# Gate and up products of a feed-forward block by seven block products instead of eight, with the activations in DRAM between two phases

## The chip, the cores and the metric

One core of one Trainium2 chip. TensorE (PE; its weight loads are PEld) multiplies, VectorE (DVE), ScalarE (ACT) and GpSimd (POOL) work on tiles in SBUF and PSUM, SyncE (SP) issues the DMAs. The metric is device time in microseconds; a program's time is the median of its runs.

## What is computed

One hybrid block over a sequence of 2048 positions and width 1024, in float32: normalise, project in, two convolutional and recurrent groups of heads, project out, add; then a feed-forward part, add, and a last norm. The feed-forward part is what matters here:

```python
D_FF = ((8 * D_MODEL + 3 * 256 - 1) // (3 * 256)) * 256
...
        x = x + jnp.einsum('bse,ed->bsd', y, w_out[l])

        h = rmsnorm(x, norm_ffn[l])
        f = jax.nn.silu(jnp.einsum('bsd,df->bsf', h, w_gate[l])) * jnp.einsum('bsd,df->bsf', h, w_up[l])
        x = x + jnp.einsum('bsf,fd->bsd', f, w_down[l])
    return rmsnorm(x, norm_final)
```

D_MODEL is 1024 and D_FF 2816: 22 blocks of 128 columns.

## The kernel before

**Float32 in three products.** Every operand of a matmul is split into a rounded part (`_hi`, a cast on ScalarE) and the rest (`_lo`, a subtraction on GpSimd or VectorE). `product` (L1328) then issues three matmuls for each chunk of 128 along the contraction: hi by hi, hi by lo, lo by hi, with the sum in a PSUM bank of 128x512.

**Halves.** The sequence is two halves of 1024 rows; a half is two tiles of 512. The first part of the kernel (projection in, convolutions, scan, norms) ends in the **row loop** (L1517): 16 rows of 128 positions, each the output projection (48 matmuls of 512 columns), the add to the residual (`add_row`, L1182 on VectorE), the square and root of the norm (L1004, L1005 on ScalarE), the scaling (L1259 on VectorE) and, one row later, eight transposes into the feed-forward's operand h2 (`turn_h2`, L1481 on PE; `h2_hi`, L977 on ScalarE; `h2_lo`, L1241 on VectorE). Rows of half 1 stay in SBUF as h2_hi and h2_lo, those of half 0 go to DRAM (`store_h2`).

**Feed-forward.** `HALVES = (1, 0)`: half 1 first, from SBUF; then half 0, whose h2 parts are loaded back. A half is 11 iterations (`iteration`, L1556). An iteration takes two blocks of 128 feed-forward columns: for each a `pair` (L1339), which is gate and up for both tiles, 2 tiles x 2 matrices x 8 chunks x 3 = 96 matmuls; then 96 down matmuls over these two blocks (L1561 to L1575), whose results VectorE adds to x2 in SBUF (`down_sum`, L1298).

```python
            def iteration(h, i, first=False):
                for b in range(2):
                    pe.wait_ge(s_wlo, Q0 + 2 * FI * h + b + 1 + 2 * i)
...
                pe.wait_ge(s_wdlo, FI * h + 1 + i)
                for t0 in range(0, TPH, 2):
```

Beside PE, an iteration has on ScalarE the casts of the next weights (`ffn_hi` L958, `down_hi` L964), the Silu and the cast of the hidden activations (`gate_and_hidden`, L1012 to L1027); on VectorE the product and the low part of the hidden activations (`hidden`, L1280 and L1283) and the 16 sums of down; on GpSimd the low parts of the weights (`split_ffn` L678, `split_down` L674, 128x2048 each). SP loads the weights one iteration ahead (`load_ffn`). After a half, `final_row` (L1307 to L1310) norms each row into `hn`, and SP stores it.

**What sets the order.** Each engine runs its own list, written out by hand; semaphores tie them. In the loops the waits compare with registers. SP's list is one queue: a DMA that waits there holds back those behind it. The order of PE at the end of the row loop is set by `TURN_LAST` (the last two `turn_h2`, inside the first `pair`).

## Time and profile before

| | us |
|---|---|
| median of 3 runs (2119.1 to 2123.15) | 2119.61 |
| the profiled execution | 2121.55 |
| its span | 2119.8 |
| busy: PE, DVE, ACT, POOL | 2056.3, 927.3, 659.5, 674.2 |

The DMAs move 172.42 MB. The busy time of PE adds up intervals in which a matmul is under way; matmuls are pipelined, so the time of one in a group is longer than the distance from one to the next. Times in the timeline count from the start of the span; the profiled execution's own time is 1.75 us longer than the span. The column PEclk is the clock granted to TensorE as a share of full speed.

### The profile page before, as it was taken

How to read it: one execution, taken by the hardware profiler on the slowest of the kernel's cores; microseconds unless marked ns; L12 is line 12 of the kernel's file. 1: busy time of each engine (PE TensorE's matmuls, PEld its weight loads, DVE VectorE, ACT ScalarE, POOL GpSimd, SP SyncE). 2: the span in 40 equal slices, each digit the busy share in tenths (PEclk: the TensorE clock that was granted, in tenths of full speed). 3: DMA queues.
4: the chain of work that ended last, by engine and by line, in shares of the span. 5: the costliest groups of instructions: out<-in, count | busy, mean ns of one | idle time of the engine just before them, and what ended most of it. 6: DMA issues, size and time to landing. Idle time of an engine off the chain costs nothing.

```text
span 2119.8 us, 22397 instructions
## 1 busy us (share of the span) xinstructions
PE 2056.3 (97%) x9130; PEld 1698.7 (80%) x9130; DVE 927.3 (44%) x1068; ACT 659.5 (31%) x792; POOL 674.2 (32%) x233
## 2 busy tenths in 40 slices
PE   6999999969999999999999999999999999999997
PEld 5887787847888888888888888888888888888886
DVE  5999899987644221222212222142222122221224
ACT  5466765664533111111121111231111111112112
POOL 2576559764523221212122121212212121211210
PEclk9999999979999999999999999999999999999999
DMA  5223232167853121111212121481211111121101
GB/s 157 58 79 101 80 99 61 59 208 246 250 170 95 44 60 40 44 55 40 59 40 59 40 59 40 139 277 40 59 40 58 41 41 58 40 59 40 40 0 79
DMA packets 189111, 172.42 MB, mean 81 GB/s; under 512 B 5854, under 2 KB 161502, under 8 KB 189066
## 3 DMA queue, kind: packets, MB, share of 16 engines
q1 hardware_dynamic: 189066, 171.81, 26.1%
q8 instruction: 29, 0.48, 0.1%
q14 instruction: 16, 0.13, 0.0%
HBM read 138.24 MB, written 33.55 MB: 81 GB/s over the span
## 4 chain that ended last, share of the span: by engine, by line
PE 90%; DVE 4%; POOL 2%; ACT 1%; issue 1%; DMA 1%; SPq 1%; DVEq 0%; POOLq 0%; ACTq 0%
PE ps L1334 26%; PE ps L1335 26%; PE ps L1336 26%; PE acc L1336 4%; PE acc L1335 4%; PE acc L1334 4%; DVE acc L1223 1%; PE ps L1359 1%; DVE wo_lo L1162 1%; PE ps L1490 1%; POOL w_lo L546 1%; DMA ny<-y_scr 0%; DVE cv L1151 0%; DVE nrs L1132 0%; DVE hn L1310 0%
## 5 line engine op out<-in xcount | busy, mean ns | idle before, releaser
L1334 PE MATMUL ps<-h_hi,wf_hi 128*128 128x512 f32 x1408 | 548.7, 390 | 0.0
L1336 PE MATMUL ps<-h_hi,wf_lo 128*128 128x512 f32 x1408 | 548.5, 390 | 0.0
L1335 PE MATMUL ps<-h_lo,wf_hi 128*128 128x512 f32 x1408 | 548.4, 390 | 0.0
L678 POOL TENSOR_TENSOR wf_lo<-w_raw,wf_hi 128x2048 fp32r<-128x2048 f32 x44 | 202.7, 4606 | 757.8 <-ACT wf_hi L958 757.8
L1280 DVE TENSOR_TENSOR act_gate<-act_gate,ps 128x512 f32<-128x512 f32 x88 | 60.5, 687 | 788.4 <-PE ps L1336 788.4
L1336 PEld LDWEIGHTS ps<-h_hi,wf_lo 128*128 128x128 f32 x1408 | 264.5, 188 | 54.6
L1334 PEld LDWEIGHTS ps<-h_hi,wf_hi 128*128 128x128 f32 x1408 | 264.5, 188 | 54.6
L1335 PEld LDWEIGHTS ps<-h_lo,wf_hi 128*128 128x128 f32 x1408 | 264.5, 188 | 54.6
L1223 DVE SCALAR_TENSOR_TENSOR acc<-glu,par,acc 128x1024 f32<-128x1024 f32 x232 | 299.0, 1289 | 7.2
L1025 ACT CAST f_hi<-act_gate 128x512 fp32r<-128x512 f32 x88 | 54.6, 620 | 495.8 <-DVE act_gate L1280 495.8
L674 POOL TENSOR_TENSOR wd_lo<-wd_raw,wd_hi 128x2048 fp32r<-128x2048 f32 x22 | 101.2, 4602 | 336.1 <-ACT wd_hi L964 336.1
L1334 PE MATMUL ps<-h_hi,w_hi 128*128 128x512 f32 x512 | 203.7, 398 | 4.2 <-POOL w_lo L546 2.6
L1298 DVE TENSOR_TENSOR x<-x,acc 128x512 f32<-128x512 f32 x176 | 120.1, 688 | 196.2 <-PE acc L1336 196.2
L1335 PE MATMUL ps<-h_lo,w_hi 128*128 128x512 f32 x512 | 201.3, 393 | 0.0
L1336 PE MATMUL ps<-h_hi,w_lo 128*128 128x512 f32 x512 | 201.1, 393 | 0.0
L964 ACT CAST wd_hi<-wd_raw 128x2048 fp32r<-128x2048 f32 x22 | 42.1, 1914 | 370.7 <-PE ps L1336 370.7
L1335 PE MATMUL ps<-wd_lo,f_hi 128*128 128x512 f32 x352 | 137.2, 390 | 0.0
L1334 PE MATMUL ps<-wd_hi,f_hi 128*128 128x512 f32 x352 | 137.1, 390 | 0.0
L1336 PE MATMUL acc<-wd_hi,f_lo 128*128 128x512 f32 x352 | 137.1, 390 | 0.0
L1336 PE MATMUL ps<-wd_hi,f_lo 128*128 128x512 f32 x352 | 137.1, 389 | 0.0
L1334 PE MATMUL acc<-wd_hi,f_hi 128*128 128x512 f32 x352 | 137.1, 389 | 0.0
L1335 PE MATMUL acc<-wd_lo,f_hi 128*128 128x512 f32 x352 | 137.0, 389 | 0.0
(170 smaller groups left out, 2745.0 us busy)
## 6 DMA issues: line engine op xcount, KB each, us to landing
w_raw<-in_w_gate SPq DMA_DIRECT2D x44, 512.0 KB, 4.1
w_raw<-in_w_up SPq DMA_DIRECT2D x44, 512.0 KB, 5.2
wd_raw<-in_w_down SPq DMA_DIRECT2D x22, 1024.0 KB, 4.8
w_raw<-in_w_in SPq DMA_DIRECT2D x32, 512.0 KB, 5.3
xt<-in_x SPq DMA_DIRECT2D x16, 512.0 KB, 3.8
x<-in_x SPq DMA_DIRECT2D x16, 512.0 KB, 6.6
out_block<-hn SPq DMA_DIRECT2D x16, 512.0 KB, 2.8
d_scr<-dst SPq DMA_DIRECT2D x8, 512.0 KB, 6.0
```

The costliest lines, as they stand in the source:

```text
L546: g.tensor_tensor(w_lo[q % 2][:, :, :, :], w_raw[q % 2][:, :, :, :], f32(w_hi[q % 2][:, :, :, :]), ALU.subtract).then_inc(s_wlo, 1)
L674: g.tensor_tensor(wd_lo[:, :, :], wd_raw[:, :, :], f32(wd_hi[:, :, :]), ALU.subtract).then_inc(s_wdlo, 1)
L678: g.tensor_tensor(wf_lo[b][:, :, :, :], w_raw[b][:, :, :, :], f32(wf_hi[b][:, :, :, :]), ALU.subtract).then_inc(s_wlo, 1)
L964: a.copy(wd_hi[:, :, :], wd_raw[:, :, :]).then_inc(s_wdhi, 1)
L1025: a.copy(f_hi[b][:, st * TILE:(st + 1) * TILE], act_gate[n][:, :]).then_inc(s_fhi, 1)
L1162: ins = v.scalar_tensor_tensor(out=wo_lo[:, k], in0=w_raw[q % 2][:, e].rearrange("p k c -> p (k c)"), scalar=w_out_gain(k), in1=f32(wo_hi[ ...
L1223: ins = v.scalar_tensor_tensor(out=into[:, :], in0=t[:, k:k + HALF], scalar=col(j, R_DW + k), in1=acc[:, :], op0=ALU.mult, op1=ALU.add)
L1280: v.tensor_tensor(act_gate[n][:, :], act_gate[n][:, :], ps[2 * st + 1], ALU.mult).then_inc(s_free[2 * st + 1], 1)
L1298: v.tensor_tensor(x2[:, t, dh * TILE:(dh + 1) * TILE], x2[:, t, dh * TILE:(dh + 1) * TILE], ps[4 + bank], ALU.add).then_inc(s_outf[bank], 1)
L1334: pe.matmul(bank, lhs[0](c), rhs[0](c), start=first, stop=False)
L1335: pe.matmul(bank, lhs[0](c), rhs[1](c), start=False, stop=False)
L1336: mm = pe.matmul(bank, lhs[1](c), rhs[0](c), start=False, stop=last)
```

## The change

**Gate and up.** For one matrix (gate or up, 256 columns: "matrix block") and one half (1024 positions), the product is a product of 2x2 blocks: the contraction in two halves of 512, the positions in two tiles of 512 (quarters A11, A12, A21, A22 of the activations), the columns in two of 128. Before, this is eight block products (two columns x two tiles x two halves of the contraction). Now it is seven, by the scheme of Strassen in Winograd's form, each of 4 chunks x 3 = 12 matmuls (`matrix_product`). The operands are sums and differences of the quarters, seven in all for a half (`a_raw`, `a_hi`, `a_lo`), and of the weights' blocks (`m_raw` holds four blocks, three of them used as they are in `b_hi`, `b_lo`; four sums `t_sum`, split into `t_hi`, `t_lo`). Products 0, 1 and 2 clear their PSUM bank, products 3 to 6 add to what a bank holds. PE takes a matrix as products 1, 2, 3, 4, 5, then 0 of the next matrix, then 6 (`two_matrices`). ScalarE copies the results of 0, 2 and 3 from PSUM (`copy_y`, `copy_p5`, `copy_u2`), VectorE adds them to 1, 5 and 4 (`sum11`, `sum22`, `sum12`); these three quarters of gate get a Silu on ScalarE and are multiplied by those of up on GpSimd (`hidden`); for the fourth, `silu21` and `hidden21` read PSUM. VectorE makes the four weight sums (`weight_sum`), ScalarE casts 1536 and 2048 columns for a matrix (`raw_hi`, `sums_hi`), GpSimd makes the low parts (`raw_lo`, `sums_lo`).

**Two phases.** Half 0 goes first. The hidden activations (`gt`) are stored to `f_scr` in DRAM, four quarters per step (`store_f`). When all 2 x 11 steps of gate and up are done, a second phase runs 22 steps of down (`down`): f and w_down are loaded, cast (`chunks_hi`) and split on GpSimd; 96 matmuls; 16 sums on VectorE into x2, which is loaded from DRAM before. Down has eight PSUM banks instead of four. Rows are normed in place and stored from x2.

**Operands of the halves.** In the row loop h2 is no longer split: ScalarE copies it (`h2_copy`), SP stores it to `h2_scr`, x2 rows to `x2_scr`. At row 11 (the end of SP's list for row 10) four quarters of half 0, 1 MB each, and the first matrix are loaded; VectorE makes four sums of 128x2048 after rows 12 and 13. ScalarE casts and GpSimd and VectorE split the seven operands around the first matrix. For half 1 GpSimd makes the sums of quarters during iterations 1 to 4, 128 columns of the contraction at a time (`quad_sums`), to DRAM; at the change of halves each of the seven operands is loaded when its last product is done (`s_pr[n]`), cast, and split on VectorE.

```diff
+                if w == LOAD_AT:
+
+                    for n in range(2):
+                        sp_.wait_ge(s_h2st[n], 16 * TPH // 2)
+                    sp_.wait_ge(s_out[3], TPH)
+                    for n, a in ((0, "A12"), (1, "A11"), (6, "A22"), (5, "A21")):
+                        sp_.dma_start(a_raw[n][:, :, :], quarter(0, a)).then_inc(s_a0, 16)
+                    load_matrix(0)
...
+            def store_f(h, i, at_step):
+
+                step = FI * h + at_step
+                for n, (c, st, done) in enumerate(((0, 0, (s_fm, 3 * step + 1)), (1, 0, (s_fm, 3 * step + 2)),
+                                                   (1, 1, (s_fm, 3 * step + 3)), (0, 1, (s_f21, step + 1)))):
+                    cols = slice(st * TILE, (st + 1) * TILE)
+                    sp_.wait_ge(*done)
+                    sp_.dma_start(f_scr[h, i, :, c, cols].rearrange("a p s -> (a p) s") if not isinstance(i, int)
+                                  else f_scr[h, i, :, c, cols], gt[:, c, cols]).then_inc(s_fst[n], 16)
...
+                    next_matrices(h, FI - 1, FI - 1)
+                    sp_.wait_ge(s_qst, 64 * len(QUADS))
+                    for n in range(7):
+                        sp_.wait_ge(s_pr[n], MH)
+                        source = {0: quarter(1, "A12"), 1: quarter(1, "A11"), 6: quarter(1, "A22")}.get(n)
+                        sp_.dma_start(a_raw[n][:, :, :], hs_scr[n - 2] if source is None else source
+                                      ).then_inc(s_ald[n], 16)
...
+                store_f(h, FI - 1, FI - 1)
...
+            def up_block(m, i, last=False):
+                if not last:
+                    raw_lo(m + 1, 0)
+                hidden(m, i, 0)
+                if not last:
+                    sums_lo(m + 1, 0)
+                hidden(m, i, 1)
+                hidden(m, i, 2)
+
+            raw_lo(0, 0)
+            pool.wait_ge(s_sum0, 4)
+            a_low(0)
+            a_low(1)
+            sums_lo(0, 0)
+            for h in range(NH):
+                first = MH * h
+                for i in range(QUADS[-1] + 1 if h == 0 else 0):
+                    gate_block(first + 2 * i)
+                    if h == 0 and i == 0:
+                        a_low(6)
...
+            def gate_block(m, i, first=False, starts=None):
+
+                if not first:
+                    act.wait_ge(s_pr[6], m)
+                if starts == 0:
+                    a_high(4)
+                    h2_copy(NT - 2)
+                if starts == 1:
+                    second_a_high(3)
+                    second_a_high(4)
+                raw_hi(m + 1, 1, i + 1)
+                silu(i, 0)
+                if starts is None:
+                    sums_hi(m + 1, 1)
+                copy_p5(m, i, 0, first)
+                if starts == 0:
+                    a_high(5)
+                if starts == 1:
+                    second_a_high(5)
+                copy_u2(m, i, 0, first)
+                if starts == 0:
+                    h2_copy(NT - 1)
+                    a_high(6)
+                if starts is not None:
+                    sums_hi(m + 1, 1)
+                silu(i, 1)
+                silu(i, 2)
+                if starts == 1:
+                    second_a_high(6)
+                copy_y(m + 1, i, 1)
+
+            def up_block(m, i, first=False, ends=None):
+
+                silu21(i, first)
+                if ends != 1:
+                    raw_hi(m + 1, 0, i + 2)
+                    sums_hi(m + 1, 0)
+                copy_p5(m, i, 1)
+                if ends == 0:
+                    second_a_high(0)
+                copy_u2(m, i, 1)
+                if ends == 0:
+                    second_a_high(1)
+                    second_a_high(2)
+                if ends == 1:
+                    chunks_hi(0, 0, 1, (s_pr[0], MATS), (s_pr[1], MATS))
+                else:
+                    copy_y(m + 1, i + 1, 0)
+
+            def chunks_hi(j, n, count, f_free, wd_free):
+
+                act.wait_ge(s_fld[n], 16 * count)
+                act.wait_ge(*f_free)
+                a.copy(f_hi[n][:, :, :], f_raw[n][:, :, :]).then_inc(s_fhi, 1)
...
+                in0, in1 = ((raw[:, 3], raw[:, 1]), (raw[:, 2], raw[:, 3]), (raw[:, 2], t[:, 0]),
+                            (raw[:, 0], t[:, 1]))[n]
+                v.tensor_tensor(into, in0, in1, ALU.subtract).then_inc(s_t, 1)
...
+            def matrix_block(m, i, b, first=False, count=None, last=False, early=(), late=()):
+
+                if first and not b:
+                    sum11(m, i, b, first)
+                    for n in early:
+                        a_low(0, n)
+                    for n in range(2):
+                        dve.wait_ge(s_x2st[n], 16 * NT // 2)
+                    for n in range(4):
+                        weight_sum(m + 1, 1 - b, n, count)
+                else:
+                    dve.wait_ge(s_pr[6], m)
+                    if not last:
+                        weight_sum(m + 1, 1 - b, 0, count)
+                        weight_sum(m + 1, 1 - b, 1)
+                    if not b:
+                        hidden21(i - 1)
+                    if not last:
+                        weight_sum(m + 1, 1 - b, 2)
+                    sum11(m, i, b, first)
+                    if not last:
+                        weight_sum(m + 1, 1 - b, 3)
+                    for n in early:
+                        a_low(1, n)
+                sum12(m, i, b, first)
+                sum22(m, i, b, first)
+                for n in late:
+                    a_low(1, n)
...
+            BANKS = [[ps[4], ps[5], ps[0], ps[5], ps[0], ps[5], ps[5]], [ps[4], ps[1], ps[0], ps[1], ps[0], ps[1], ps[1]]]
+
+            def matrix_product(n, m, i, b, new_half=None, first=False):
+
+                if new_half is not None:
+                    if (new_half, n) in A_LO_POOL:
+                        pe.wait_ge(s_alo_pool, A_LO_POOL[new_half, n])
+                    else:
+                        pe.wait_ge(s_alo_dve, A_LO_DVE[new_half, n])
+                if n == 0:
+                    pe.wait_ge(s_mlo, 2 * m + 1)
+                    if not (first and b == 0):
+                        pe.wait_ge(s_copy, copied(m - 1, "y"))
+                elif n == 1:
+                    if not first:
+                        pe.wait_ge(s_f21 if b else s_silu, i if b else 4 * i)
+                elif n == 2:
+                    pe.wait_ge(s_mlo, 2 * m + 2)
+                    if not (first and b == 0):
+                        pe.wait_ge(s_c, summed_quarter(m - 1, "12"))
+                else:
+                    pe.wait_ge(*((s_c, summed_quarter(m, "11")), (s_copy, copied(m, "p5")),
+                                 (s_copy, copied(m, "u2")), (s_c, summed_quarter(m, "22")))[n - 3])
+                whi, wlo = ((b_hi, b_lo, n), (b_hi, b_lo, n), (t_hi, t_lo, 0), (t_hi, t_lo, 1), (b_hi, b_lo, 2),
+                            (t_hi, t_lo, 2), (t_hi, t_lo, 3))[n][:2]
+                c = (0, 1, 0, 1, 2, 2, 3)[n]
+                product(BANKS[b][n], (lambda k: whi[b][:, c, k], lambda k: wlo[b][:, c, k]),
+                        (lambda k: a_hi[n][:, k], lambda k: a_lo[n][:, k]), range(KH), start=n < 3, more=n >= 3
+                        ).then_inc(s_pr[n], 1)
+
+            def two_matrices(m, i, new_half=None, first=False, last=False, next_half=None, between=None):
+
                 for b in range(2):
-                    pe.wait_ge(s_wlo, Q0 + 2 * FI * h + b + 1 + 2 * i)
-                    if first and b == 0:
-                        pair(wf_hi[b], wf_lo[b], h2_hi, h2_lo, PPAIRS, last_tiles, last_rows)
-                    else:
-                        pair(wf_hi[b], wf_lo[b], h2_hi, h2_lo, PPAIRS + 2 * FI * h + b + 2 * i)
-                pe.wait_ge(s_wdlo, FI * h + 1 + i)
+                    for n in range(1, 6):
+                        if between and not b:
+                            between(n)
+                        matrix_product(n, m + b, i, b, None if b else new_half, first)
+                    if b == 0:
+                        matrix_product(0, m + 1, i, 1, None, first)
...
+            def down(j, n, first=False):
+
+                pe.wait_ge(s_flo, j + 1)
+                pe.wait_ge(s_wdlo, j + 1)
```

**ScalarE where the row loop ends.** Before, from the norm of row 15 to the feed-forward's loop (`wf_hi`, `wd_hi` weights; `h_hi` here is h2):

```order
L1004 ACTIVATE junk,ssq<-x_115 128x1024 [waits out_bank_read3]
L1005 ACTIVATE rstd<-ssq,eps 128x1 [waits act_step]
L958 CAST wf_hi_54<-w_raw_80 128x2048 [waits w_loaded1,out_bank_done3]
L977 CAST h_hi<-ps 128x4x128 [waits turned0]
L977 CAST h_hi<-ps 128x4x128 [waits turned1]
L964 CAST wd_hi<-wd_raw 128x2048 [waits w_down_loaded]
```

Now, from behind the norm of row 15 (`a_raw_62` to `a_raw_66` are operands 2 to 6, `a_hi_` their rounded parts, `t_sum_84` and `t_hi_80` the sums of matrix 0, `t_hi_81` of matrix 1, `h2t` the copies of rows 14 and 15; h2's two pieces of a row are two copies):

```order
L1166 CAST a_hi_69<-a_raw_62 128x2048 [waits out_bank_done3,first_half_sums]
L1176 CAST t_hi_80<-t_sum_84 128x2048 [waits weight_sums]
L1166 CAST a_hi_70<-a_raw_63 128x2048
L1237 COPY y2s<-acc 128x512 [waits product_done0]
L1166 CAST a_hi_71<-a_raw_64 128x2048
L1156 COPY h2t_137<-ps 128x512 [waits turned0,h2_stored0]
...
L1171 CAST b_hi_77<-m_raw_75 128x1536 [waits matrix_loaded1]
...
L1221 ACTIVATE gt<-gt 128x512 [waits quarter_summed]
L1245 COPY p5s<-ps 128x512 [waits product_done2]
L1166 CAST a_hi_72<-a_raw_65 128x2048
...
L1166 CAST a_hi_73<-a_raw_66 128x2048
L1176 CAST t_hi_81<-t_sum_85 128x2048 [waits weight_sums]
```

Two casts of 2048 columns and one row of h2 stood behind that norm; now there are seven casts of 2048, one of 1536, the copies and a Silu, and the sums of matrix 1 come after the last operand.

**GpSimd at the same place.** Before, after the last two parts of y, the first weights (`wf_lo`) and w_down:

```order
L646 TENSOR_TENSOR y_lo_101<-y_raw_93,y_hi_97 128x1024 [waits y_hi_ready]
L646 TENSOR_TENSOR y_lo_102<-y_raw_94,y_hi_98 128x1024 [waits y_hi_ready]
L678 TENSOR_TENSOR wf_lo_55<-w_raw_79,wf_hi_53 128x2048 [waits w_hi_ready]
L678 TENSOR_TENSOR wf_lo_56<-w_raw_80,wf_hi_54 128x2048 [waits w_hi_ready]
L674 TENSOR_TENSOR wd_lo<-wd_raw,wd_hi 128x2048 [waits wd_hi_ready]
```

Now (`b_lo_78` and `t_lo_82` are matrix 0, `b_lo_79` and `t_lo_83` matrix 1, `a_lo_53`, `a_lo_54`, `a_lo_59` operands 0, 1 and 6):

```order
L809 TENSOR_TENSOR b_lo_78<-m_raw_74,b_hi_76 128x1536 [waits matrix_hi_ready]
L820 TENSOR_TENSOR a_lo_53<-a_raw_60,a_hi_67 128x2048 [waits a_hi_ready,first_half_sums]
L820 TENSOR_TENSOR a_lo_54<-a_raw_61,a_hi_68 128x2048 [waits a_hi_ready]
L815 TENSOR_TENSOR t_lo_82<-t_sum_84,t_hi_80 128x2048 [waits matrix_hi_ready]
L809 TENSOR_TENSOR b_lo_79<-m_raw_75,b_hi_77 128x1536 [waits matrix_hi_ready]
L815 TENSOR_TENSOR t_lo_83<-t_sum_85,t_hi_81 128x2048 [waits matrix_hi_ready]
L820 TENSOR_TENSOR a_lo_59<-a_raw_66,a_hi_73 128x2048 [waits a_hi_ready]
```

Operands 0, 1 and 6 are split here, operand 6 behind both parts of matrix 1; operands 2 to 5 are VectorE's.

**VectorE in the loop.** Before, the hidden activations of an iteration (`act_gate` holds Silu of gate, `ps` up), ahead of the sums of down:

```order
L1280 TENSOR_TENSOR act_gate_104<-act_gate_104,ps 128x512 [waits pair_done1,pair_free0]
...
L1283 TENSOR_TENSOR f_lo_61<-act_gate_104,f_hi_59 128x512 [waits f_hi_ready]
L1280 TENSOR_TENSOR act_gate_105<-act_gate_105,ps 128x512 [waits pair_done3,pair_free2]
...
L1283 TENSOR_TENSOR f_lo_61<-act_gate_105,f_hi_59 128x512 [waits f_hi_ready]
...
L1280 TENSOR_TENSOR act_gate_106<-act_gate_106,ps 128x512 [waits pair_done1,pair_free0]
...
L1283 TENSOR_TENSOR f_lo_62<-act_gate_106,f_hi_60 128x512 [waits f_hi_ready]
```

Now, the work beside an up matrix (`m_raw_74` and `t_sum_84` belong to the next gate matrix, `ps` and `acc` are PSUM):

```order
L1571 TENSOR_TENSOR t_sum_84<-m_raw_74 128x512 [waits matrix_loaded0]
L1571 TENSOR_TENSOR t_sum_84<-m_raw_74 128x512
...
L1571 TENSOR_TENSOR t_sum_84<-m_raw_74,t_sum_84 128x512 [waits weight_sums]
...
L1605 TENSOR_TENSOR y2s<-y2s,ps 128x512 [waits psum_copied]
...
L1571 TENSOR_TENSOR t_sum_84<-m_raw_74,t_sum_84 128x512 [waits weight_sums]
...
L1612 TENSOR_TENSOR u2s<-u2s,ps 128x512 [waits psum_copied]
...
L1619 TENSOR_TENSOR p5s<-p5s,ps 128x512 [waits psum_copied]
```

The products of Silu and up have gone to GpSimd but for one quarter in four; four weight sums and three sums of a copy and a bank stand in their place, one weight sum between two of the others.

## Rows read from the trace of the kernel before

**Rows 1.** The page, part 1: busy us, share of the span, instructions.

```profile
PE 2056.3 (97%) x9130; PEld 1698.7 (80%) x9130; DVE 927.3 (44%) x1068; ACT 659.5 (31%) x792; POOL 674.2 (32%) x233
```

**Rows 2.** The page, part 4: the chain that ended last, by engine.

```profile
PE 90%; DVE 4%; POOL 2%; ACT 1%; issue 1%; DMA 1%; SPq 1%; DVEq 0%; POOLq 0%; ACTq 0%
```

**Rows 3.** Windows; PE, PEld, DVE, ACT, POOL busy (x count), PEclk, DMA share, GB/s.

```profile
800.00:1300.00 500.00, 500.00 (x2208) 414.35 (x2207) 121.89 (x178) 91.11 (x94) 105.90 (x23) 1.00 0.17 48
```

**Rows 4.** Groups by line and form: busy us, mean ns | idle before.

```profile
L1334 PE MATMUL ps<-h_hi,wf_hi 128*128 128x512 f32 x1408 | 548.7, 390 | 0.0
...
L678 POOL TENSOR_TENSOR wf_lo<-w_raw,wf_hi 128x2048 fp32r<-128x2048 f32 x44 | 202.7, 4606 | 757.8 <-ACT wf_hi L958 757.8
...
L1336 PE MATMUL acc<-wd_hi,f_lo 128*128 128x512 f32 x352 | 137.1, 390 | 0.0
...
L1283 DVE TENSOR_TENSOR f_lo<-act_gate,f_hi 128x512 fp32r<-128x512 f32 x88 | 60.9, 693 | 61.9 <-ACT f_hi L1025 61.9
...
L958 ACT CAST wf_hi<-w_raw 128x2048 fp32r<-128x2048 f32 x44 | 83.9, 1906 | 3.7 <-PE ps L1336 3.5 <-DMA w_raw<-in_w_up 0.2
...
L1025 ACT CAST f_hi<-act_gate 128x512 fp32r<-128x512 f32 x88 | 54.6, 620 | 495.8 <-DVE act_gate L1280 495.8
...
L565 POOL TENSOR_TENSOR glu<-glu,sg 128x512 f32<-128x512 f32 x16 | 19.6, 1225 | 32.3 <-ACT sg L775 32.3
...
L1134 DVE TENSOR_TENSOR nd<-nd,nrs 128x2048 f32<-128x2048 f32 x4 | 10.2, 2542 | 0.1
...
L1126 DVE TENSOR_TENSOR nd<-nd,ps 128x2048 f32<-128x2048 f32 x2 | 4.6, 2284 | 2.1 <-PE ps L1385 2.1
```

**Rows 5.** Timeline where the row loop ends (start us, us): PE, DVE, ACT.

```profile
669.11 0.39 PE L1336 MATMUL ps<-wo_hi,y_lo 128*128 128x512 f32 x1
670.88 1.06 PE L1490 MATMUL ps<-ident,hn 128*128 128x128 f32 x8 [1.38 <-issue]
671.70 0.48 PE L1334 MATMUL ps<-h_hi,wf_hi 128*128 128x512 f32 x1
...
669.54 0.75 DVE L1182 SCALAR_TENSOR_TENSOR x<-ps,rms,x 128x512 f32<-128x512 f32 x1 [1.97 <-PE ps L1336]
...
672.50 1.07 ACT L1004 ACTIVATE junk<-x 128x1024 bf16<-128x1024 f32 x1
...
674.22 1.29 DVE L1259 SCALAR_TENSOR_TENSOR hn<-x,rstd,g_row 128x1024 f32<-128x1024 f32 x1
```

**Rows 6.** Timeline of one PE wait, and the windows around it (columns of rows 3).

```profile
466.96 0.80 PE L1334 MATMUL ps<-wo_hi,y_hi 128*128 128x512 f32 x1 [7.23 <-DVE wo_lo L1162]
...
462.00:464.00 2.00, 0.00 (x0) 0.00 (x0) 1.96 (x3) 2.00 (x2) 1.72 (x1) 0.59 1.03 340
...
470.00:472.00 2.00, 2.00 (x6) 1.52 (x6) 1.97 (x2) 0.00 (x0) 1.92 (x2) 0.50 0.00 0
472.00:474.00 2.00, 2.00 (x9) 1.61 (x8) 1.93 (x4) 0.00 (x0) 0.84 (x1) 0.85 0.00 0
474.00:476.00 2.00, 2.00 (x15) 1.75 (x13) 2.00 (x4) 0.56 (x1) 0.00 (x0) 1.00 0.00 0
```

**Rows 7.** DMA issues: count, KB each, median us to landing.

```profile
wd_raw<-in_w_down SPq DMA_DIRECT2D x22, 1024.0 KB, 4.8
...
h_lo<-hlo_scr SPq DMA_DIRECT2D x2, 2048.0 KB, 14.2
```

**Rows 8.** Timeline of VectorE and GpSimd, 299 to 340 us.

```profile
299.03 10.55 DVE L1223 SCALAR_TENSOR_TENSOR acc<-glu,par,acc 128x1024 f32<-128x1024 f32 x8
...
312.39 19.84 DVE L1223 SCALAR_TENSOR_TENSOR acc<-glu,par,acc 128x1024 f32<-128x1024 f32 x15
...
320.86 4.62 POOL L546 TENSOR_TENSOR w_lo<-w_raw,w_hi 128x2048 fp32r<-128x2048 f32 x1
```

**Rows 9.** Timeline of the last PE instruction and a late VectorE one.

```profile
2108.64 0.39 PE L1336 MATMUL ps<-wd_hi,f_lo 128*128 128x512 f32 x1
...
2113.90 1.28 DVE L1310 SCALAR_TENSOR_TENSOR hn<-x,rstd,gfin 128x1024 f32<-128x1024 f32 x1 [1.29 <-DMA out_block<-hn]
```

More of the change, by code:

```diff
@@ L1029, in _ @@
[L1029 to L1045 removed]
+                    row_std(w)
@@ L1048, in _ @@
+            with act.Fori((FI + 1) // 2, FI) as i:
+                for n in range(2):
+                    chunk_step(2 * i + n, n, i + 1)
+            for t in range(TPH):
+                final_row(1, t)
         @block.vector
@@ L1173, in add_row @@
                 dve.wait_ge(s_xr[w % 4], 16 * (w // 4 + 1))
[L1174 removed]
+                line = row[w % 4]
                 for group in range(2):
@@ L1327, in _, with product @@
         def _(pe):
-            def product(bank, lhs, rhs, chunks, start=True, stop=True, before=None):
+            def product(bank, lhs, rhs, chunks, start=True, stop=True, before=None, more=False):
                 for n, c in enumerate(chunks):
```

675 lines of the change are left out of this document (437 added, 238 removed).

## The prediction

> **What bounds the kernel now.** Read three views in this order. Busy time of the engines says TensorE has 97% of the span and the next engine under half [rows 1]. The chain of waits says the same of the end: 90% of it is PE [rows 2]. The busy time by stretch then shows where: in the feed-forward PE is busy without a gap at granted clock 1.00, 2208 matmuls in 500 us, so 0.2265 us from one to the next, while VectorE has 122 of those 500 us, ScalarE 91 and GpSimd 106 [rows 3]. The 390 ns of one matmul in the groups [rows 4] is a latency that overlaps the next; the price is the spacing, 0.2266 us, since 6336 of them fill the stretch from 671.7 to 2108.9 but for one 0.9 us turn [rows 5, 9]. So here a matmul less is time less, as long as no gap opens.
>
> **What it removes.** Before: 11 iterations x 2 halves x 2 blocks x 2 tiles x 2 matrices x 8 chunks x 3 = 4224 gate and up matmuls (the three groups of 1408, one of them in [rows 4]). Now: 44 matrix blocks x 7 products x 4 chunks x 3 = 3696, of the same 128x512 form. 528 fewer x 0.2266 = **-119.6**. The 2112 down matmuls stay.
>
> **What it adds inside the loop, beside PE.** A product is 12 x 0.2266 = 2.72 us, a matrix 19.03. Count t from the start of product 1; PE runs 1, 2, 3, 4, 5, then 0 of the next matrix, then 6. VectorE per matrix: four weight sums and three quarter sums of 128x512 at 0.69 [rows 4], half a product more: some 5.2 us. ScalarE: casts of 1536 and 2048 columns (1.4 and 1.9), three copies and two Silu at 0.6: about 6.4. GpSimd: subtractions of 1536 and 2048 (3.5 and 4.6) and 1.5 products at 1.2: about 9.9. None is near 19. What matters is order, so follow the two shortest slacks.
> - Product 3 goes into the bank of product 1 and waits until VectorE has read it. VectorE starts at product 6's end: two weight sums, the hidden product, a third sum, done at 3.0; product 1 is out at 2.9; the quarter sum ends at 3.8; product 3 is due at 5.44. Slack 1.6.
> - Product 4 waits for ScalarE's copy of product 2. ScalarE first casts the sums (1.9 us), which wait for the fourth weight sum at 4.5: 6.5, then the copy: 7.1; product 4 is due at 8.16. Slack 1.0.
> Products 5 and 6 have 1.8; weights are ready some 8 us ahead; a raw matrix has 16 us to land, wd_raw of the same 1 MB took 4.8 [rows 7]; stores of f go out on SP after the loads and land before their tile is rewritten. So I cost the loop at nothing. Its bounds: nothing, to 0.5 us a matrix (22 us), if the 1.0 is used up by waits that the rows don't show.
>
> **What it adds at the seams, where PE does wait.**
> - *Row loop.* At row 11 SP queues 4 MB of activations and 1 MB of weights ahead of the y rows for row 13. 4 MB took 14.2 us in the reload of before [rows 7], so 5 MB take 17.7, and with the y load about 21; a row is 48 x 0.2266 + 0.9 = 11.8, two are 23.6, less a cast and a subtraction of 1024 columns (half of 1.9 and 4.6). About **+2** (0 to 8). The four sums of halves (2.3 each) fall into VectorE's free time of rows 12 and 13.
> - *First matrix.* Take T = 669.5, the row loop's end [rows 5]. Before, PE went on after 1.4 us of waiting. Now a chain must run: last add 670.3, ScalarE's square and root 671.9, VectorE's reciprocal and scaling 673.4, four weight sums 676.3, cast 678.3, GpSimd's subtraction 683.0 (4.6). Products 0 and 1 end at 675.9, so product 2 waits 7.2. The second: ScalarE casts operands 3 and 4, copies row 14, casts matrix 1, and after product 2 operand 5 (about 690); VectorE splits it (692.7) and only then makes matrix 1's sums (695.6); cast 697.6; GpSimd splits these sums (702.3) and then operand 6 (706.9), because it stands behind them. Product 6 was due at 699.3: 7.7 more. With the clock (below) 18.6, less the 1.4 of before: **+17.2**.
> - *Change of halves.* Each of seven operands can be loaded only when its last product is done, then cast (1.9) and split on VectorE (2.4, between 2.3 and 2.5 [rows 4]). At the first matrix of half 1 the quarter sum waits for the last f store, which SP issues behind the seventh load: about 6.8. Then sum 7.5, weight sum 8.2, operand 3 at 10.6; product 3 was due at 5.44: 5.2. Operand 6 comes 3.3 late. With the clock **+9.8** (4 to 16).
> - *Phase two.* GpSimd makes its last hidden product at 15.8 of the last matrix, then splits f and w_down, 4.6 each: 25.0. PE ended at 16.3: 8.8, with the clock **+10.8**. From then on a step is 96 matmuls, 21.8 us, against 9.2 on GpSimd, 11 on VectorE and 2 MB on the queues: hidden, and so is the last-row work of half 0, since eight banks let PE run 10.9 us ahead.
> - *End.* Rows are scaled in place, so the wait of 1.3 us for an out store goes [rows 9]: **-1.3**. Late next are VectorE's four scalings.
>
> **The clock.** PE stood idle from 459.7 to 467.0; the granted clock fell to 0.5 (1.2 GHz of the two levels) inside that gap, stayed there when PE went on, and was back at 1.00 (2.4 GHz) at about 473 [rows 6]: six us at half speed, three lost. So I add 1.3 to 2 to each of the four gaps above 5 us (about 7 in all, contained in the sums); bounds 0 and 14.
>
> **Sum.** -119.6 + 2 + 17.2 + 9.8 + 10.8 - 1.3 = -81.1. The profiled execution took 2121.55 (span 2119.8), which gives 2040.5; it lies 1.9 above the median of the three runs, 2119.61, so as a median **2038**. With the row loop, the halves and the clock at their ends: 2023 to 2057.
>
> **Rivals.**
> 1. *The slack of the loop is used up.* ScalarE's copy comes 0.5 to 1 us late in every matrix: 44 x that, +22 to +44, 2060 to 2082. For it: 1.0 us is all there is, and every wait in the loop compares registers. Against: the loop of before had as many waits and 2208 matmuls show no gap [rows 3].
> 2. *The seams are dearer.* Each gap costs a longer half-speed stretch and the halves' stores land later: 30 us more, 2068.
> 3. *VectorE's weight sums stand behind GpSimd.* This is the slower case. If a VectorE instruction with both inputs in SBUF could not run while GpSimd reads SBUF, the third weight sum of a gate matrix would wait for the 3.5 us split until 5.3, product 3 would come 1.3 late and product 4 another 0.5; in an up matrix the fourth sum would stand behind that split and a hidden product until 7.05, product 4 2.2 late. 4.0 for two matrices, 88 for 44, more than the 81 won: 2126. It decides from 1.85 us per matrix on. Against: the taps have two SBUF inputs; eight of them took 10.55 us, 1.32 each, with GpSimd mostly idle, and fifteen took 19.84, 1.32 each, while GpSimd ran a 4.62 us subtraction in their midst, itself no longer than its mean of 4.6 [rows 8, 4]. The Trainium skill, "SBUF — State Buffer", section "Who interferes with whom", says that of these two the one that starts second blocks fully until the first ends; by that rule this rival would be the forecast. The rows speak against it for this pair of engines, and I go by them.
> 4. *It does not do what it says:* a product that adds to a bank without clearing it is spaced wider. At 0.25 instead of 0.2266 3696 matmuls cost 86 us more, about 2125. The down matmuls of before, five of six of which add to a filled bank, speak against it: same 390 ns [rows 4], same spacing.
>
> **Chances.** Forecast 0.70, rival 1 0.17, rival 2 0.08, rival 3 0.03, rival 4 0.02. The forecast with its ends and the near part of rivals 1 and 2 give 2022 to 2068 for 8 in 10. Measurement can tell 0.2%, 4.2 us, from no change: faster 0.95, the same 0.01, slower 0.04 (rivals 3 and 4 with little left between).
>
> **What would show it.** In the changed profile: about 8602 matmuls; in a stretch inside either half of phase one some 4.41 matmuls per us at clock 1.00 with no idle PE (else rival 1, and the waits then name ScalarE's copy); PE waits of 7 to 8 us twice near 676 and 700, 5 and 3 at the change of halves, 9 at phase two, each with the clock at 0.5 behind it. VectorE's 128x512 sums at 0.69 under GpSimd's splits (else rival 3). I am wrong if the loop's spacing exceeds 0.235, or if the seams together cost less than 25 or more than 60 us.

## The result and the profile after

The changed kernel takes 2107.24 us (median of 4 runs, 2105.9 to 2108.78), the kernel before beside it 2121.26 (2119.1 to 2123.15): a ratio of 0.9935, 95% interval 0.9923 to 0.9947. So it is faster, by 14 us where 81 were forecast; 2107 lies far above the range. The profiled execution took 2107.95, its span 2106.2.

The page answers to [rows 1, 2]:

```profile
PE 1975.9 (94%) x8602; PEld 1606.7 (76%) x8602; DVE 1155.1 (55%) x1205; ACT 783.4 (37%) x896; POOL 1063.9 (51%) x384
...
PE 72%; DVE 11%; issue 8%; POOL 4%; ACT 2%; DMA 2%; SPq 1%; DVEq 0%; ACTq 0%; POOLq 0%
```

528 matmuls are gone, as forecast, and PE's busy time fell by 80 us; but PE no longer fills the span (94% instead of 97%), and of the chain that ended last DVE now holds 11% instead of 4%. A stretch inside half 1 (columns as in [rows 3]):

```profile
1250.00:1500.00 250.00, 240.21 (x1035) 192.39 (x1034) 92.23 (x93) 77.69 (x88) 126.16 (x44) 1.00 0.27 83
```

1035 matmuls in 250 us are 0.2416 us from one to the next, at clock 1.00. In the kernel before it was 0.2265 [rows 3]. PE now waits inside the loop. The waits of PE, summed by what ended them (us in total, times, longest), say for what:

```profile
PE acc L1716 <- DVE gt L1605: 23.2, 20, 2.1
PE ps L1716 <- ACT p5s L1245: 10.1, 19, 0.5
```

The first is product 3 of a gate matrix, the second product 4 of an up matrix: the two products with the shortest slacks (product 4 of a gate matrix is 0.14 us late, less than this view counts). The timeline of one iteration (start us, us, engine, line) shows what is late there. A gate matrix from 1407.9, an up matrix from 1428.5:

```profile
1407.89 1.29 DVE L1571 TENSOR_TENSOR t_sum<-m_raw 128x512 f32<-128x512 f32 x2 [4.76 <-PE ps L1718]
1409.10 0.68 DVE L1627 TENSOR_TENSOR gt<-gt,ps 128x512 f32<-128x512 f32 x1
1409.70 3.78 DVE L1571 TENSOR_TENSOR t_sum<-m_raw,t_sum 128x512 f32<-128x512 f32 x1
1413.40 0.67 DVE L1605 TENSOR_TENSOR gt<-y2s,acc 128x512 f32<-128x512 f32 x1
...
1429.80 0.69 DVE L1571 TENSOR_TENSOR t_sum<-m_raw,t_sum 128x512 f32<-128x512 f32 x1
1431.19 0.69 DVE L1605 TENSOR_TENSOR y2s<-y2s,ps 128x512 f32<-128x512 f32 x1 [0.70 <-PE ps L1718]
1431.80 2.76 DVE L1571 TENSOR_TENSOR t_sum<-m_raw,t_sum 128x512 f32<-128x512 f32 x1
...
1409.43 3.50 POOL L809 TENSOR_TENSOR b_lo<-m_raw,b_hi 128x1536 fp32r<-128x1536 f32 x1 [4.85 <-ACT b_hi L1171]
...
1430.50 3.51 POOL L809 TENSOR_TENSOR b_lo<-m_raw,b_hi 128x1536 fp32r<-128x1536 f32 x1 [9.18 <-ACT b_hi L1171]
1433.96 1.75 POOL L829 TENSOR_TENSOR gt<-gt,y2s 128x512 f32<-128x512 f32 x1
...
1414.13 0.50 PE L1716 MATMUL acc<-a_hi,t_hi 128*128 128x512 f32 x1 [0.94 <-DVE gt L1605]
...
1437.03 0.50 PE L1716 MATMUL ps<-a_hi,b_hi 128*128 128x512 f32 x1 [0.54 <-ACT p5s L1245]
```

In the gate matrix GpSimd starts its subtraction of 128x1536 at 1409.43. VectorE's third weight sum starts at 1409.70 and takes 3.78 us instead of 0.69; it ends 0.55 after GpSimd's instruction (1409.43 + 3.50 = 1412.93). Behind it the quarter sum (L1605) is late, and PE waits for that at product 3. In the up matrix the third sum (1429.80) is through before GpSimd starts; the quarter sum, whose second input `ps` is in PSUM, takes 0.69 while GpSimd works; the fourth sum, both inputs in SBUF, takes 2.76 and again ends 0.55 after GpSimd's subtraction (1434.01). Now GpSimd is held in turn: its product (L829) takes 1.75 us where the next one, of the same size, takes 1.28. No idle time shows on VectorE: the blocked time stands inside the instruction. So the groups tell it by a mean that is too long for the shape:

```profile
L1571 DVE TENSOR_TENSOR t_sum<-m_raw,t_sum 128x512 f32<-128x512 f32 x88 | 163.4, 1857 | 0.9
...
L1605 DVE TENSOR_TENSOR y2s<-y2s,ps 128x512 f32<-128x512 f32 x22 | 15.1, 688 | 22.9 <-PE ps L1718 22.9
```

Same engine, operation and size: 1857 ns with both inputs in SBUF, 688 with one in PSUM. Over the whole trace, 50 of the 176 weight sums began while GpSimd was at work, and all 50 took longer than 0.8 us; none of the other 126 did. Of the 154 sums with one input in PSUM (L1605 to L1627) 69 began while GpSimd was at work, and none took longer. An iteration takes 40.45 us (from one L1627 on VectorE to the next) where its two matrices of 84 matmuls, 0.2266 us apart, take 38.07.

**The other waits of PE**, at the seams:

```profile
638.42 0.79 PE L1716 MATMUL ps<-wo_hi,y_hi 128*128 128x512 f32 x1 [3.76 <-POOL y_lo L781]
...
675.28 0.39 PE L1718 MATMUL ps<-wo_hi,y_lo 128*128 128x512 f32 x1
...
688.87 0.77 PE L1716 MATMUL ps<-a_hi,t_hi 128*128 128x512 f32 x1 [6.83 <-POOL t_lo L815]
...
712.84 0.79 PE L1716 MATMUL acc<-a_hi,t_hi 128*128 128x512 f32 x1 [6.36 <-POOL a_lo L820]
...
1163.43 0.79 PE L1716 MATMUL acc<-a_hi,t_hi 128*128 128x512 f32 x1 [6.65 <-DVE a_lo L1547]
...
1180.24 0.80 PE L1716 MATMUL acc<-a_hi,t_hi 128*128 128x512 f32 x1 [2.85 <-DVE a_lo L1547]
...
1614.91 0.77 PE L1716 MATMUL ps<-wd_hi,f_hi 128*128 128x512 f32 x1 [7.41 <-POOL wd_lo L879]
...
2096.44 0.39 PE L1718 MATMUL ps<-wd_hi,f_lo 128*128 128x512 f32 x1
```

Each of these six is followed by a stretch at half speed, as [rows 6] had it, which cost 2.5 to 3.0 us; for the second one:

```profile
686.00:688.00 2.00, 0.00 (x0) 0.00 (x0) 2.00 (x1) 2.00 (x2) 2.00 (x1) 0.50 0.00 0
...
690.00:692.00 2.00, 2.00 (x7) 1.52 (x6) 2.00 (x3) 1.97 (x3) 1.42 (x1) 0.50 0.84 239
```

**The balance.** From the row loop's end (last matmul 669.11 before, 675.28 now) to PE's last (2108.64 and 2096.44) PE needed 1439.5 us before and 1421.2 now. Against the terms of the prediction:

| term | forecast | measured |
|---|---|---|
| matmuls | -119.6 | -119.6 |
| row loop | +2 | +6.2 (675.28 less 669.11) |
| first matrix | +17.2 | about +18 (6.8 and 6.4 of waiting, some 3 behind each at half speed, less 1.4) |
| change of halves | +9.8 | about +18 (6.65 and 2.85, two short waits, some 3 behind each long one at half speed) |
| phase two | +10.8 | about +11 (7.4, a wait of 0.8, half speed) |
| loop | 0 | **about +54** (what is left: 1421.2 - 1439.5 = -18.3 is all but the row loop and the end) |
| end | -1.3 | -1.4 |

The sum is -13.6, the difference of the spans. The 54 can be counted: nine periods in half 1 are 21.4 us longer than nine times 38.07, nine in half 0 28.6 (up to 42.9 for one, in the iterations that sum quarters for half 1), and the rest lies in the iterations at the seams. Some of it is the clock: behind the sums of quarters PE waits 2.08 or 2.09 us before product 3, four times, and after two of these waits (786.08 and 912.23, not 828.99 and 870.59) the clock fell and cost 1.7 us more. The windows behind the first and the second of them:

```profile
788.00:790.00 2.00, 2.00 (x6) 1.62 (x5) 0.00 (x0) 1.05 (x2) 1.36 (x1) 0.50 1.08 281
...
830.00:832.00 2.00, 2.00 (x9) 1.31 (x7) 0.00 (x0) 1.96 (x2) 0.44 (x1) 1.00 1.00 294
```

### The profile page after: what moved, and what is told of

The parts are those of the page before. It is cut to its first block, busy times and chain, and to the rows that moved or that the text cites. A ratio compares the mean times of both kernels' runs of the same rounds, so it can differ in the third digit from the quotient of the medians.

```text
span 2106.2 us, 23378 instructions
## 1 busy us (share of the span) xinstructions
PE 1975.9 (94%) x8602; PEld 1606.7 (76%) x8602; DVE 1155.1 (55%) x1205; ACT 783.4 (37%) x896; POOL 1063.9 (51%) x384
## 4 chain that ended last, share of the span: by engine, by line
PE 72%; DVE 11%; issue 8%; POOL 4%; ACT 2%; DMA 2%; SPq 1%; DVEq 0%; ACTq 0%; POOLq 0%
PE ps L1716 17%; PE ps L1718 17%; PE ps L1717 17%; PE acc L1716 7%; PE acc L1718 6%; PE acc L1717 6%; DVE t_sum L1571 5%; DVE acc L1532 1%; DVE x L1694 1%; DVE x L1685 1%; PE ps L1741 1%; DVE wo_lo L1471 1%; POOL t_lo L815 1%; DVE gt L1605 1%; ACT p5s L1245 1%
## 5 line engine op out<-in xcount | busy, mean ns | idle before, releaser
L809 POOL TENSOR_TENSOR b_lo<-m_raw,b_hi 128x1536 fp32r<-128x1536 f32 x44 | 155.8, 3542 | 280.5 <-ACT b_hi L1171 280.5
L815 POOL TENSOR_TENSOR t_lo<-t_sum,t_hi 128x2048 fp32r<-128x2048 f32 x44 | 202.5, 4603 | 121.7 <-ACT t_hi L1176 121.7
L1685 DVE TENSOR_TENSOR x<-x,ps 128x512 f32<-128x512 f32 x264 | 179.5, 686 | 118.5 <-PE ps L1718 105.8
L876 POOL TENSOR_TENSOR f_lo<-f_raw,f_hi 128x2048 fp32r<-128x2048 f32 x22 | 102.3, 4648 | 255.2 <-ACT f_hi L1312 255.2
L1716 PE MATMUL ps<-a_hi,t_hi 128*128 128x512 f32 x440 | 172.5, 392 | 8.0 <-POOL t_lo L815 6.8
L1717 PE MATMUL ps<-a_lo,t_hi 128*128 128x512 f32 x440 | 172.2, 391 | 0.0
L1718 PE MATMUL ps<-a_hi,t_lo 128*128 128x512 f32 x440 | 172.1, 391 | 0.0
L1571 DVE TENSOR_TENSOR t_sum<-m_raw,t_sum 128x512 f32<-128x512 f32 x88 | 163.4, 1857 | 0.9
L1716 PE MATMUL acc<-a_hi,t_hi 128*128 128x512 f32 x264 | 109.7, 416 | 39.0 <-DVE gt L1605 23.2
L1716 PE MATMUL ps<-wo_hi,y_hi 128*128 128x512 f32 x256 | 107.8, 421 | 13.7 <-DVE wo_lo L1471 9.9
```

Source lines behind the costliest of these rows:

```text
L809: g.tensor_tensor(b_lo[b][:, :, :, :], m_raw[b][:, 0:3], f32(b_hi[b][:, :, :, :]), ALU.subtract).then_inc(s_mlo, 1)
L815: g.tensor_tensor(t_lo[b][:, :, :, :], t_sum[b][:, :, :, :], f32(t_hi[b][:, :, :, :]), ALU.subtract).then_inc(s_mlo, 1)
L876: g.tensor_tensor(f_lo[n][:, :, :], f_raw[n][:, :, :], f32(f_hi[n][:, :, :]), ALU.subtract).then_inc(s_flo, 1)
L1571: v.tensor_tensor(into, in0, in1, ALU.subtract).then_inc(s_t, 1)
L1685: v.tensor_tensor(x2[h][t][:, cols], x2[h][t][:, cols], ps[DOWN[bank]], ALU.add).then_inc(s_downf, 1)
L1716: pe.matmul(bank, lhs[0](c), rhs[0](c), start=first, stop=False, skip_group_check=more)
```

## Experiments

Two theories of the loop. **A:** a VectorE instruction with both inputs in SBUF and a GpSimd instruction exclude each other; the one that starts second waits for the other's end (every GpSimd instruction of the loop reads SBUF, so no run tells whether one that only writes would do the same). **B:** the order of the loop is too tight by itself (rival 1). Each kernel was timed beside the kernel before, which took 2122.18 with the first four and 2121.22 with the second four.

### GpSimd held back

```diff
-            def raw_lo(m, b):
...
+            def raw_lo(m, b, held=True):
...
+                if held:
+                    pool.wait_ge(s_t, 4 * m + 4)
                 pool.wait_ge(s_mhi, 2 * m + 1)
```

> GpSimd's low part of the next matrix waits until VectorE has made that matrix's four weight sums (in the loop; not in the first two matrices of a half); nothing else moves, no work is added or left out. Theory A (a VectorE instruction with both inputs in SBUF and a GpSimd instruction exclude each other): the third sum of a gate matrix falls from 3.78 to 0.69 us, the fourth of an up matrix from 2.76 to 0.69, the waits of 0.94 and 0.54 us before products 3 and 4 go, an iteration of two matrices takes 38.1 us instead of 40.45; 20 iterations x 2.4 = 48, so about 2059 (2050 to 2068). Theory B (the order of the loop has no slack, whatever GpSimd does): the waits move from VectorE's sum to ScalarE's copy, an iteration stays above 39.5, 2090 or more. Holding GpSimd back could also make it late for product 0 of the next matrix (its low part would be done 8 us into a matrix, and is due at 13.6): not expected.

Measured: 2051.68, ratio 0.967 (0.9653 to 0.9686), so 56 us less by one wait on GpSimd, inside the range expected. The same window, and the groups of the sums and of GpSimd's subtraction:

```profile
1250.00:1500.00 250.00, 250.00 (x1105) 207.01 (x1104) 65.78 (x101) 82.83 (x94) 127.30 (x44) 1.00 0.28 85
```

```profile
L811 POOL TENSOR_TENSOR b_lo<-m_raw,b_hi 128x1536 fp32r<-128x1536 f32 x44 | 154.3, 3508 | 358.3 <-DVE t_sum L1576 352.2 <-ACT b_hi L1176 6.1
...
L1576 DVE TENSOR_TENSOR t_sum<-m_raw,t_sum 128x512 f32<-128x512 f32 x88 | 60.4, 686 | 0.9
```

1105 matmuls in 250 us, no wait; the sums take 686 ns, a regular iteration 38.08. GpSimd now idles 358 us before that subtraction instead of 280, and in the loop PE waits for nothing. Theory B is out: the order as written had slack enough. It does not yet say that it is the inputs' place that counts.

The wait has a price at the end of half 0. GpSimd's subtraction of 128x2048 comes later there and meets VectorE's splits of two operands of half 1, which take 2.74 and 6.71 us (4.53 and 2.28 in the changed kernel, 2.29 without GpSimd beside them). PE's wait at product 6 of the last matrix of half 0 grows from 0.34 to 2.62.

### The same work at the same time, one input in PSUM

VectorE writes sums one and three also to a free PSUM bank; three and four read it there. GpSimd is not held back.

```diff
-                in0, in1 = ((raw[:, 3], raw[:, 1]), (raw[:, 2], raw[:, 3]), (raw[:, 2], t[:, 0]),
-                            (raw[:, 0], t[:, 1]))[n]
+                in0, in1 = ((raw[:, 3], raw[:, 1]), (raw[:, 2], raw[:, 3]), (raw[:, 2], z[0]), (raw[:, 0], z[1]))[n]
+                if n in (0, 2):
+                    v.tensor_tensor(z[n // 2], in0, in1, ALU.subtract).then_inc(s_tp, 1)
                 v.tensor_tensor(into, in0, in1, ALU.subtract).then_inc(s_t, 1)
```

> Undoes nothing in the order: VectorE writes the first and the third weight sum twice, to SBUF as before and to a free PSUM bank, and the third and fourth sum read their second input from there; so these have one input in SBUF, while GpSimd runs at the same time as before. Costs VectorE two more instructions of 0.69 us a matrix. Theory A: third and fourth sums take 0.69 us although GpSimd runs beside them; sums are done 1.4 us later than without any collision, so the copy before product 4 is 0.3 to 0.4 us late per matrix, an iteration takes 38.1 to 39.0 instead of 40.45, about 2065 to 2085. Theory C (GpSimd and VectorE collide because they work on the same tiles of weights, or VectorE is slowed by anything that GpSimd does): the sums stay at 2.8 to 3.8 us, and the time is 2107 or more.

Measured: 2077.59, 0.9795 (0.9778 to 0.9811). The timeline, first of a regular iteration, then of one in which GpSimd still sums quarters:

```profile
1311.79 3.73 POOL L810 TENSOR_TENSOR b_lo<-m_raw,b_hi 128x1536 fp32r<-128x1536 f32 x1 [4.85 <-ACT b_hi L1172]
...
1312.66 0.69 DVE L1575 TENSOR_TENSOR ps<-m_raw,ps 128x512 f32<-128x512 f32 x1
1313.26 0.68 DVE L1576 TENSOR_TENSOR t_sum<-m_raw,ps 128x512 f32<-128x512 f32 x1
...
1314.46 0.68 DVE L1576 TENSOR_TENSOR t_sum<-m_raw,ps 128x512 f32<-128x512 f32 x1
...
778.00 5.66 DVE L1576 TENSOR_TENSOR t_sum<-m_raw 128x512 f32<-128x512 f32 x2
...
784.78 0.67 DVE L1576 TENSOR_TENSOR t_sum<-m_raw,ps 128x512 f32<-128x512 f32 x1
```

All three sums run at 0.68 inside GpSimd's 3.73 us, which reads the same weights: theory A holds, and theory C (the same tiles, or any work on GpSimd, slow them) falls. Regular iterations take 38.08; the late copy that was expected did not come, so the slack at product 4 was larger than computed. What stays is the other half of the collision: with four sums of quarters on GpSimd the first two sums, still with both inputs in SBUF, took 5.66 us for two, and those iterations 42.9 to 44.6, with a wait of 3.87 us before product 3 and 1.7 to 2.6 lost at half speed behind it. Most of the 26 us by which this kernel is behind the last one lie there.

### The sums of quarters moved

```diff
...
+                    if i - 1 in QUADS:
+                        quad_sums(QUADS.index(i - 1))
...
-                    if i in QUADS:
-                        quad_sums(QUADS.index(i))
```

> As the kernel with GpSimd held back, and the four sums of quarters for half 1 (5.5 us on GpSimd in each of four iterations) stand in the next gate matrix, behind the low part of its sums, instead of at the end of an iteration, where they run into VectorE's weight sums. Theory A: the four iterations that took 41.4 to 42.9 us come down to 38.1 like the others; against the kernel with GpSimd held back alone 0 to 8 us less. Theory B: no difference.

Measured: 2049.96, 0.9664 (0.9647 to 0.968). All iterations of the loop are at 37.98 to 38.08; with GpSimd held back alone the four had been 38.3 to 39.9. 1.7 us less in the medians is not more than their scatter.

### The change of halves

```diff
                         sp_.dma_start(a_raw[n][:, :, :], hs_scr[n - 2] if source is None else source
                                       ).then_inc(s_ald[n], 16)
+                        if n == 2:
+                            store_f(h, FI - 1, FI - 1, (0,))
...
-                store_f(h, FI - 1, FI - 1)
+                store_f(h, FI - 1, FI - 1, range(1 - h, 4))
...
-                    matrix_block(MH, FI, 0, count=FI + 1, early=(3, 4, 5), late=(6,))
+                    matrix_block(MH, FI, 0, count=FI + 1, early=(3, 4, 5, 6))
```

> As the kernel with GpSimd held back and the sums of quarters moved, and two edits at the change of halves: the first quarter of the last hidden activations is stored before the loads of operands 3 to 6 instead of behind all seven, and operand 6 is cast and split right behind operand 5. Theory: VectorE's first quarter sum of half 1 waited 5.2 us for that store; without it the wait of 6.65 us before product 3 falls under 2 and that of 2.85 before product 6 under 1, and the half-speed stretches of about 2.9 us behind them go: 8 to 14 us less than the kernel with the sums of quarters moved. Rival: the casts and splits of seven operands are the bound there; then the wait before product 3 stays above 4 and the gain is under 4 us.

Measured: 2045.7, 0.9645 (0.9629 to 0.9661): 4 us less, half of what was expected at the least. The trace is of an execution of 2041.05.

```profile
1114.16 0.50 PE L1724 MATMUL ps<-a_hi,t_hi 128*128 128x512 f32 x1 [2.62 <-DVE p5s L1627]
1123.98 0.50 PE L1724 MATMUL acc<-a_hi,t_hi 128*128 128x512 f32 x1 [1.36 <-DVE a_lo L1555]
1129.50 0.69 PE L1724 MATMUL ps<-a_hi,b_hi 128*128 128x512 f32 x1 [2.50 <-DVE a_lo L1555]
```

The wait before product 3 fell from 6.57 to 1.36 and that of 2.85 before product 6 went, but one of 2.50 came before product 4, for the split of its operand on VectorE. Neither theory nor rival has this whole. It is the same exclusion, at another place: GpSimd waits for the weight sums only, and these splits stand behind them:

```profile
1122.40 4.90 POOL L815 TENSOR_TENSOR b_lo<-m_raw,b_hi 128x1536 fp32r<-128x1536 f32 x1 [4.23 <-ACT b_hi L1180]
...
1123.85 5.59 DVE L1555 TENSOR_TENSOR a_lo<-a_raw,a_hi 128x2048 fp32r<-128x2048 f32 x1
```

In the kernel with the sums of quarters moved, VectorE came to these splits after GpSimd's subtraction had ended, and three of them took 6.69 us together. Now the split of operand 4 begins while GpSimd is at work and takes 5.59, and PE goes on when it ends (1129.50). No run makes GpSimd wait for these splits; in the last kernel below this one still takes 5.60, and the wait of 2.50 is still there. The 2.62 at product 6 is the wait at the end of half 0 that came with GpSimd held back. The store held VectorE's first quarter sum for 5.2 us in the changed kernel; the prediction had named this hold (its own 5.2 is the lateness of product 3). That it was most of the wait before product 3 is shown: with the store moved that wait is 5.2 us shorter.

### First matrix, phase two, row loop, and all of it

The first matrix: VectorE takes the split of matrix 0's sums and of operand 6 from GpSimd, ScalarE's casts are put in the order in which PE wants them, the last x2 rows are stored first.

```diff
-            sums_lo(0, 0)
+            pool.wait_ge(s_mlo, 2)
...
-                    if h == 0 and i == 0:
-                        a_low(6)
...
+            v.tensor_tensor(t_lo[0][:, :, :, :], t_sum[0][:, :, :, :], f32(t_hi[0][:, :, :, :]), ALU.subtract
+                            ).then_inc(s_mlo, 1)
```

> As the kernel with the change of halves edited, and the first matrix rearranged: VectorE splits matrix 0's sums and operand 6 (2.3 us for 128x2048 against 4.6 on GpSimd), ScalarE casts operands 4, 5, 6 and matrix 1 ahead of the Silu, SP stores both last rows of x2 before the copies of h2. Theory: the wait before product 2 (6.9 us) falls by the 2.3 us of the faster engine, to about 4.6; operand 6 no longer stands behind both splits of matrix 1, so the wait before product 6 (7.3 us) and its half-speed stretch of 2.9 us go: 9 to 13 us less than the kernel it starts from. Rival: with VectorE and GpSimd excluding each other, the sum of their work at this place stays the bound, and a new wait of 4 us or more stands at product 5, 6 or 0; then under 5 us are gained.

Measured: 2033.21, 0.9584 (0.9568 to 0.96): 12.5 less than the kernel it starts from. Its trace is of an execution of 2040.23, so only single waits are read from it. The wait before product 2:

```profile
687.26 0.58 PE L1747 MATMUL ps<-a_hi,t_hi 128*128 128x512 f32 x1 [4.70 <-DVE t_lo L1691]
```

As expected 4.70; operand 6 makes no wait any more, one of 3.6 came at product 3 of the next matrix, behind VectorE's weight sums, which had waited for a load of weights; the last kernel below does not have it.

Phase two: GpSimd splits the first f and w_down ahead of its last two products.

```diff
                     sums_lo(m + 1, 0)
+                else:
+                    chunks_lo(0, 0)
                 hidden(m, i, 1)
                 hidden(m, i, 2)
```

> As the kernel with the change of halves edited, and in the last matrix GpSimd splits the first f and w_down ahead of the last two hidden products instead of behind them. Theory: the splits start at the casts, 5 us earlier; the wait of 7.4 us before phase two falls to about 2.5, and the clock stays at 1.00 across it, so 5 + 2.9 = about 8 us less. If the clock falls to 0.5 in a wait of 2.5 us too, only 5.

Measured: 2040.16, 0.9617 (0.9601 to 0.9633): 5.5 less, near the smaller of the two; the four runs of the kernel it starts from lie 6.4 us apart, so the time alone could not tell 5 from 8. The trace can: the wait fell as expected, but the clock fell too:

```profile
1548.53 0.77 PE L1727 MATMUL ps<-wd_hi,f_hi 128*128 128x512 f32 x1 [2.53 <-POOL wd_lo L867]
```

```profile
1546.00:1548.00 2.00, 0.00 (x0) 0.00 (x0) 0.69 (x1) 1.92 (x2) 2.00 (x1) 1.00 0.00 0
1548.00:1550.00 2.00, 1.48 (x4) 1.23 (x5) 0.00 (x0) 1.78 (x1) 2.00 (x3) 0.55 0.00 0
```

The row loop: two quarters at row 10, two at row 11, the first matrix at row 12.

```diff
-                    for n, a in ((0, "A12"), (1, "A11"), (6, "A22"), (5, "A21")):
-                        sp_.dma_start(a_raw[n][:, :, :], quarter(0, a)).then_inc(s_a0, 16)
+                for n, a in {0: ((0, "A12"), (1, "A11")), 1: ((6, "A22"), (5, "A21"))}.get(w - LOAD_AT, ()):
+                    sp_.dma_start(a_raw[n][:, :, :], quarter(0, a)).then_inc(s_a0, 16)
+                if w == LOAD_AT + 2:
                     load_matrix(0)
```

> As the kernel with the change of halves edited, and the 5 MB at row 10 of the row loop spread over three rows (two quarters at row 10, two at 11, the first matrix at 12). Theory: the y part of row 13 landed late behind them; the wait of 3.8 us before that row and its half-speed stretch go, 6 us less, if the sums and splits that need the quarters do not come later than the row loop's end; if they do, the wait before the first products grows by as much and nothing is gained.

Measured: 2038.66, 0.961 (0.9594 to 0.9626): 7 less. No wait is left in the row loop, and the first matrix waits no longer than it did (6.8 and 6.5).

> All of it: GpSimd held back, sums of quarters moved, change of halves, first matrix, phase two and row loop. If the gains are of separate waits they add: about 9 to 13, 8 and 6 below the kernel with the change of halves edited (2046), 2019 to 2024; if the row loop's gain is lost in the first matrix, 2025 to 2030.

Measured: **2022.08**, 0.9539 (0.9521 to 0.9558), the fastest: the gains of the three (12.5, 5.5 and 7.0 below 2045.7) add to 2020.7. Its page:

```profile
PE 1945.2 (96%) x8602; PEld 1601.5 (79%) x8602; DVE 1059.0 (52%) x1207; ACT 785.8 (39%) x896; POOL 1048.6 (52%) x382
```

## Why the prediction was wrong

**The count and the spacing held.** 8602 matmuls, 0.2266 us apart wherever nothing waits and the clock is 1.00; 119.6 us are what they are worth. The two products that the prediction named as the shortest slacks are where PE waits in the loop. With GpSimd held back, and nothing else changed, the time is 2051.68, inside the range that was forecast.

**The step that failed** is the loop's term: it was put at nothing and measured at about 54 us. Rival 3, which would have priced it, was set aside by one reading, "the taps have two SBUF inputs". They have one. `acc`, into which the taps add (L1223), is a PSUM tensor, so [rows 8] could not show a collision whatever the ports do, and the 1.32 us with GpSimd beside them say nothing of two SBUF inputs. On this row a chance of 0.03 was given to what came true. The trace of before had rows that speak to the question. The last scaling of a row reads `x` and `gfin`, both in SBUF:

```profile
1394.79 1.28 DVE L1310 SCALAR_TENSOR_TENSOR hn<-x,rstd,gfin 128x1024 f32<-128x1024 f32 x1 [0.39 <-DMA out_block<-hn]
...
1397.32 4.86 DVE L1310 SCALAR_TENSOR_TENSOR hn<-x,rstd,gfin 128x1024 f32<-128x1024 f32 x1 [1.18 <-DMA out_block<-hn]
...
1396.50 4.60 POOL L674 TENSOR_TENSOR wd_lo<-wd_raw,wd_hi 128x2048 fp32r<-128x2048 f32 x1 [19.36 <-ACT wd_hi L964]
```

1.28 us without GpSimd, 4.86 with it: it begins 0.8 after a subtraction on GpSimd and ends 1.08 after that has ended. The scans of the first part (L1151, inputs in SBUF) show it as well: 2.28 us alone, 3.37 to 4.51 in the five that began while GpSimd was at work. In the feed-forward's loop of before the pair did not meet (none of the 88 L1283 ran while GpSimd worked; its mean is 693 [rows 4]), so nothing there was slow. The Trainium skill, "SBUF — State Buffer", section "Who interferes with whom", states that a VectorE instruction with two SBUF inputs contends with a GpSimd instruction that reads SBUF, and that the second is fully blocked; the trace agrees (3.78 instead of 0.69 us), and it agrees with that section on an instruction with at most one SBUF input, which does not contend (0.68 with one input in PSUM). The rule was cited and then set aside on a row that did not bear on it.

**Rival 3 as priced** was 4.0 us for two matrices, 88 in all, 2126. Its mechanism is the one, place by place: the third sum of a gate matrix, the fourth of an up matrix, products 3 and 4. Its size is 2.4 in a regular iteration. Product 3 was put 1.3 late and is 1.1 (1414.13); product 4 of an up matrix was put 2.2 late and is 0.7, since the fourth sum got its turn before GpSimd's next product, which the price had put first. What the price left out are the sums of quarters: those iterations lose up to 4.8, up to 1.7 of it at half speed. So the case came out between the forecast and the rival: faster, by a sixth of the forecast.

**Rival 1** falls: with GpSimd held back, the loop as written runs without a wait. **Rival 2** came true by less than half: the seams cost 53 us where the sum had 40, 13 more against the 30 it had put. **Rival 4** falls too: products that add to a filled bank are spaced at 0.2266.

**The seams** were sized well where the rows gave the durations (first matrix, phase two, end) and low where queues decide. In two of them the sum is nearer than its parts: the first matrix waited 6.8 and 6.4 where 7.2 and 7.7 were put, phase two 7.4 where 8.8 was, and half-speed stretches longer than put (5.6 for 3.7, and 2.5 for 2) made up for most of it, which is luck. The row loop lost 6.2 instead of 2, inside its bounds: a wait of 3.76 for the y part of row 13, and the half-speed stretch behind it, which the sum had not put there. The change of halves lost 18 against bounds of 4 to 16: its two waits were 6.65 and 2.85 where 5.2 and 3.3 were put, so what was missed is mostly the clock, two stretches of some 3 us where 1.3 had been added. In all six waits at the seams had such a stretch behind them, not four, and each cost 2.5 to 3.0, more than the 1.3 to 2 of the sum; [rows 6] had shown three, and the prediction gave no reason for less. That is 16.6 us against the 7 of the sum, most of what the seams were short. Without the loop's loss the sum would have been about 12 too low: the kernel without collisions in the loop takes 2050.
